# One change to the opening of a two-layer mixer kernel: order of the first loads, roots on ScalarE, turned copies on VectorE, second tile's c and h in parts

**Profile.** The page is one execution under the profiler, slowest core; times in us unless marked ns, Lnnn a source line. Parts: engine busy times, 40 slices in busy tenths (PEclk is TensorE's granted clock), DMA queues, the critical chain, the costliest instruction groups (busy, mean ns, idle before and its releaser), DMA issues.

```text
span 476.6 us, 9731 instructions; the slowest of 8 cores (475.6 to 476.6 us)
## 1 busy us (share of the span) xinstructions
PE 465.5 (98%) x2690; PEld 255.3 (54%) x2690; DVE 332.1 (70%) x495; ACT 202.8 (43%) x438; POOL 194.0 (41%) x358
## 2 busy tenths in 40 slices
PE   6999999999999999999999999999999999999995
PEld 4755665555554444555555565555555444455552
DVE  2565677868766776876667788767677577666766
ACT  5753444544434442654444434334443433333335
POOL 3734334555624453453254335425543353231120
PEclk9999999999999999999999999999999999999998
DMA  7999996491100003233979377312221022101114
GB/s 214 163 154 207 221 173 106 111 263 25 24 2 23 22 14 76 30 67 63 158 123 146 67 138 124 62 56 70 86 69 45 22 66 68 45 1 45 45 45 177
DMA packets 37927, 43.09 MB, mean 90 GB/s; under 512 B 29137, under 2 KB 29265, under 8 KB 37362
## 3 DMA queue, kind: packets, MB, share of 16 engines
q0 software_dynamic: 4752, 17.04, 22.9%
q1 hardware_dynamic: 33122, 25.43, 19.8%
HBM read 44.23 MB, written 8.39 MB: 110 GB/s over the span
## 4 chain that ended last, share of the span: by engine, by line
PE 94%; ACT 2%; DMA 1%; issue 1%; DVE 1%; POOL 1%; DVEq 0%; SPq 0%; ACTq 0%; POOLq 0%
PE bank L640 69%; PE bank L734 23%; ACT squares L755 1%; DMA x_sb<-x_in 1%; PE bank L694 1%; POOL pre L1034 1%; DVE xt L864 1%; PE bank L656 0%; PE bank L713 0%; ACT xs L760 0%; PE bank L673 0%; DVE x_sb L984 0%; DVEq L551 0%; DVE og L972 0%; POOL pre L1031 0%
## 5 line engine op out<-in xcount | busy, mean ns | idle before, releaser
L640 PE MATMUL bank<-xs,win 128*128 128x384 bf16 (+5 forms) x1920 | 344.9, 337 | 0.6 <-ACT xs L760 0.6
L640 PEld LDWEIGHTS bank<-xs,win 128*128 128x128 bf16 x1920 | 186.7, 98 | 148.9 <-issue 1.2
L734 PE MATMUL bank<-wout,y 128*128 128x512 bf16 x504 | 117.6, 379 | 0.0
L1089 POOL TENSOR_TENSOR y<-c,sz 128x384 bf16<-128x384 f32 (+2 forms) x40 | 43.7, 1093 | 152.4 <-DVE c L895 134.7
L734 PEld LDWEIGHTS bank<-wout,y 128*128 128x128 bf16 x504 | 49.3, 98 | 55.0
L963 DVE TENSOR_TENSOR og<-bank,gpost 128x512 f32<-128x512 f32 x63 | 43.0, 687 | 50.0 <-ACT squares L817 49.5
L778 ACT ACTIVATE c<-ch,par_sb 128x384 f32<-128x384 f32 (+2 forms) x40 | 29.2, 730 | 103.8 <-DVE ch L877 103.8
L817 ACT ACTIVATE squares<-bank 128x512 bf16<-128x512 f32 x63 | 37.5, 595 | 82.9 <-PE bank L734 82.7
L888 DVE SCALAR_TENSOR_TENSOR c<-ch,par_sb,c 128x384 f32<-128x384 f32 (+2 forms) x80 | 51.5, 644 | 21.0 <-ACT c L778 16.8
L864 DVE SCALAR_TENSOR_TENSOR xt<-x_sb,pre,gpre 128x1024 bf16<-128x1024 f32 x32 | 41.0, 1281 | 10.1 <-POOL pre L1034 9.1
L800 ACT ACTIVATE sz<-bank 128x384 f32<-128x384 f32 (+2 forms) x80 | 39.5, 503 | 15.5 <-PE bank L640 15.4
(11 more groups left out here) (66 smaller groups left out, 232.4 us busy)
## 6 DMA issues: line engine op xcount, KB each, us to landing
x_sb<-x_in SPq DMA_DIRECT2D x16, 512.0 KB, 9.6
o<-x_sb SPq DMA_DIRECT2D x15, 512.0 KB, 2.6
win<-w_in POOLq DMA_DIRECT2D x7, 768.0 KB, 13.2
wout<-w_out POOLq DMA_DIRECT2D x4, 1024.0 KB, 23.4
win<-w_in POOLq DMA_DIRECT2D x7, 512.0 KB, 8.6
win<-w_in POOLq DMA_DIRECT2D x5, 256.0 KB, 6.9
og<-w_u POOLq DMA_DIRECT2D x4, 256.0 KB, 10.2
gpost<-gains SPq DMA_DIRECT2D x2, 512.0 KB, 14.1
```

Source lines behind the costliest of these rows:

```text
L640: mm = e.matmul(b[:, f:w], lhsT=win_sb[j][:, q, k, :], rhs=xs_of(l, i)[:, k, f:w], start=(k == 0), stop=(k == KC - 1))
L734: mm = e.matmul(bank[0:rows, :], lhsT=y_of(l, i)[:, k, at:at + rows], rhs=wout_sb[:, h, k, :], start=(k == order[0]), stop=(k == order[-1]))
L1089: e.tensor_tensor(out=y_of(l, i)[:, b, fo:w], in0=c_sb[n % 2][:, fo:w], in1=sz_sb[z % 3][:, fo:w], op=ALU.mult).then_inc(ya_done, 1)
```

**Timings so far.**

| | before |
|---|---|
| median of 3 runs | 478.53 us (478.4 to 479.51) |
| the profiled execution's own time | 478.12 us |
| its span, slowest core (cores: 475.6 to 476.6) | 476.6 us |
| PE busy | 465.5 us (98%) |
| DVE, ACT, POOL busy | 332.1, 202.8, 194.0 us |
| chain that ended last, by engine | PE 94%, ACT 2%, DMA 1%, DVE 1%, POOL 1% |
| granted TensorE clock, mean by core | 0.996 to 0.999 |

**Reference program.**

```python
hn = rmsnorm(x, pre_norm[l])
proj = einsum('bsd,dc->bsc', hn, w_in[l])       # 3072 columns
b_a, c_a, h_a, z_a, u_b, z_b = six slices of 512
y_a = b_a * causal_depthwise_conv3(c_a * h_a, conv_w[l], conv_b[l]) * silu(z_a)
y_b = multiscale_pool(u_b, w_pool[l], pool_scale[l]) * silu(z_b)
out = einsum('bsc,cd->bsd', concat([y_a, y_b]), w_out[l])
x = x + rmsnorm(out, post_norm[l])
```

**Change tried.** In the first two tiles of layer 0 the root moves from GpSimd's power to ScalarE's Ln and Exp, in line behind the squares (the new PR branch); ScalarE loads the table of Ln at the start and that of Silu in a new stage WS. Six of the seven turned parts of those tiles are copied to xs by VectorE. The row of gains is asked for on ScalarE's queue, the parameters behind the x of both tiles. GpSimd asks for the c and h chunks of the first weights once the halo part is there, for z, the rest of the first block's weights once the fourth part is there. New stages HC and HH do the c and h projections of the second tile for its first and second part alone, and AC and AH of that tile then do only the third. AZ and AB of the first block come ahead of the second tile's AC, BU and BZ behind it, and the taps (AT) stand behind the TR stages. The WM counts differ: 24, 10, 16, 12, 24 become 20, 8, 14, 8, 4, and 8 behind the first AC.

```diff
@@ -70,6 +70,11 @@
 
 
 def by_pe(l, i):
+
+    return l == 0 and i < 2
+
+
+def root_before(l, i):
 
     return l == 0 and i < 2
 
@@ -193,40 +198,39 @@
     def first_block():
 
         group(("AC", 0, 0, 0))
-        put(("TR", 0, 0, 1))
+        put(("WM", 0, 8, 0), ("XT", 0, 0, 1), ("TR", 0, 0, 1), ("PQ", 0, 1, 1), ("PR", 0, 1, 1), ("XT", 0, 1, 1))
         group(("AH", 0, 0, 0))
-        put(("TR", 0, 1, 1), ("WP", 0, 0, 0), ("WP", 0, 0, 1), ("AT", 0, 0, 0))
-        group(("BZ", 0, 0, 0))
-        put(("TR", 0, 2, 1))
+        put(("PQ", 0, 2, 1), ("PR", 0, 2, 1), ("WS", 0, 0, 0), ("HC", 0, 0, 1), ("HH", 0, 0, 1))
+        group(("AZ", 0, 0, 0))
+        put(("TR", 0, 1, 1), ("XT", 0, 2, 1), ("HC", 0, 1, 1), ("HH", 0, 1, 1))
+        put(("WP", 0, 0, 0), ("WP", 0, 0, 1), ("TR", 0, 2, 1), ("AT", 0, 0, 0))
+        group(("AB", 0, 0, 0))
+        group(("AC", 0, 0, 1))
+        group(("AH", 0, 0, 1))
+        put(("AT", 0, 0, 1))
+        group(("AZ", 0, 0, 1))
         group(("BU", 0, 0, 0))
         put(*[("UH",) + b for b in following.pop(0)])
-        group(("AC", 0, 0, 1))
-        group(("AH", 0, 0, 1))
+        group(("BZ", 0, 0, 0))
         group(("BP", 0, 0, 0))
-        put(("AT", 0, 0, 1))
         group(("BU", 0, 0, 1))
+        put(*[("UH",) + b for b in following.pop(0)])
+        group(("AB", 0, 0, 1))
+        put(("WP", 0, 1, 0), ("WP", 0, 1, 1))
         group(("BZ", 0, 0, 1))
-        group(("AZ", 0, 0, 0))
-        put(*[("UH",) + b for b in following.pop(0)])
         group(("BP", 0, 0, 1))
-        group(("AZ", 0, 0, 1))
-        put(("WP", 0, 1, 0), ("WP", 0, 1, 1))
-        group(("AB", 0, 0, 0))
-        group(("AB", 0, 0, 1))
 
     put(("LX", 0, 0, 0), ("LX", 0, 0, 1), ("UH",) + blocks[0])
-    put(("GB", 0, 0, 0), ("WM", 0, 24, 0))
+    put(("GB", 0, 0, 0), ("WM", 0, 20, 0))
     early(1, 0)
     early(0, 0)
-    put(("LQ", 0, Q_C, 0), ("LQ", 0, Q_H, 0))
+    put(("LQ", 0, Q_C, 0), ("LQ", 0, Q_H, 0), ("LQ", 0, Q_Z, 0), ("LU", 0, 0, 0), ("LP", 0, 0, 0), ("LQ", 0, Q_B, 0),
+        ("LQ", 0, Q_ZB, 0))
+    put(("TR", 0, 1, 0), ("WM", 0, 8, 0))
     early(2, 0)
+    put(("TR", 0, 0, 0), ("WM", 0, 14, 0))
     early(3, 0)
-    put(("TR", 0, 1, 0), ("WM", 0, 10, 0), ("TR", 0, 0, 0), ("WM", 0, 16, 0), ("LU", 0, 0, 0), ("LP", 0, 0, 0))
-    early(0, 1)
-    put(("TR", 0, 2, 0), ("WM", 0, 12, 0), ("TR", 0, 3, 0), ("WM", 0, 24, 0), ("LQ", 0, Q_ZB, 0))
-    early(1, 1)
-    put(("LQ", 0, Q_Z, 0), ("LQ", 0, Q_B, 0))
-    early(2, 1)
+    put(("TR", 0, 2, 0), ("WM", 0, 8, 0), ("TR", 0, 3, 0), ("PQ", 0, 0, 1), ("PR", 0, 0, 1), ("WM", 0, 4, 0))
     put(("LU", 0, 1, 0), ("LP", 0, 1, 0), ("LW", 0, 1, 0))
     due.append([7, ("LU", 0, 2, 0)])
     due.append([8, ("LW", 0, 2, 0)])
@@ -300,7 +304,9 @@
     nSilu = count("AZ", "BZ")
     nPQ = count("PQ")
     nXT = count("XT")
-    nTR = count("TR")
+    turned_by_dve = [("TR", 0, 1, 0), ("TR", 0, 0, 0), ("TR", 0, len(PARTS[0]) - 1, 0), ("TR", 0, 0, 1), ("TR", 0, 1, 1), ("TR", 0, 2, 1)]
+    nTR = {s: n + 1 for n, s in enumerate(s for s in plan if s[0] == "TR" and s not in turned_by_dve)}
+    nPR = {s: n + 1 for n, s in enumerate(s for s in plan if s[0] == "PR" and not root_before(s[1], s[3]))}
     nWP = count("WP")
     nLU = count("LU")
     nOM, total = {}, 0
@@ -327,6 +333,8 @@
     opening = {}
     for s in projected:
         opening.setdefault((s[1], s[3]), s)
+    split = (projected[0],)
+    pieced = {("AC", 0, 0, 1): "HC", ("AH", 0, 0, 1): "HH"}
     nG = {s: n + 1 for n, s in enumerate(groups)}
     NB = 8
     NPRE, NPOST = len(nPQ), len(nOR)
@@ -358,6 +366,7 @@
         ones_sb = sb("ones", [128, 128], BF16)
         ident_sb = sb("ident", [128, 128], BF16)
         power_sb = sb("power", [128, 1], F32)
+        eps_sb = sb("eps", [128, 1], F32)
         corr_sb = sb("corr", [128, 16], F32)
         c_sb = [sb(f"c{i}", [128, W], F32) for i in range(2)]
         ch_sb = [sb(f"ch{i}", [128, CH + W], F32) for i in range(2)]
@@ -405,6 +414,10 @@
         pre_rstd = sem("pre_rstd")
         xt_done = sem("xt_done")
         xs_copied = sem("xs_copied")
+        xs_copied_dve = sem("xs_copied_dve")
+        eps_set = sem("eps_set")
+        pre_ln = sem("pre_ln")
+        pre_rstd_act = sem("pre_rstd_act")
         om_summed = sem("om_summed")
         og_done = sem("og_done")
         post_mean = sem("post_mean")
@@ -528,6 +541,10 @@
 
             return (d_wut, 16 * (j + 1)) if l > 0 else (d_wut0[j], 16)
 
+        def copied_by(s):
+
+            return (xs_copied_dve, turned_by_dve.index(s) + 1) if s in turned_by_dve else (xs_copied, nTR[s])
+
         def wait_drained(e, s):
 
             kind, l, b, i = s
@@ -544,7 +561,7 @@
             elif kind == "WP":
                 e.wait_ge(*map_copied(l, b, i))
             elif kind == "TR":
-                e.wait_ge(xs_copied, nTR[s])
+                e.wait_ge(*copied_by(s))
             else:
                 e.wait_ge(og_done, nOM[s])
 
@@ -557,13 +574,11 @@
                     if kind == "LX":
                         if i == 2:
                             e.wait_ge(d_wa[1], 16)
-                        if i == 0:
-                            e.dma_start(out=grow_of, in_=gains[0, 0, 0:1, :]).then_inc(d_grow, 16)
                         for p in ((1, 0, 2, 3) if i == 0 else range(len(PARTS[i]))):
                             slot = PARTS[i][p][2]
                             at = 0 if slot is None else HALO + SUB * slot
                             e.dma_start(out=x_of(p, i), in_=x_in[at:at + PARTS[i][p][1], :]).then_inc(d_x[i][p], 16)
-                        if i == 0:
+                        if i == 1:
                             e.dma_start(out=par_sb[:], in_=par[:, :]).then_inc(d_par, 16)
                     elif kind == "LG" and p == 0:
                         e.wait_ge(xt_done, max(nXT[t] for t in turned if t[1] == l - 1))
@@ -616,30 +631,45 @@
                 def wait_part(l, p, i):
 
                     if by_pe(l, i):
-                        e.wait_ge(xs_copied, nTR[("TR", l, p, i)])
+                        e.wait_ge(*copied_by(("TR", l, p, i)))
                     else:
                         e.wait_ge(*turn_of(("XT", l, p, i)))
 
                 def project(s, q):
                     l, j, i = s[1:]
-                    if s == opening[(l, i)]:
-                        for p in range(len(PARTS[i]) - (s == projected[0])):
+                    if s in pieced:
+                        wait_part(l, len(PARTS[i]) - 1, i)
+                    elif s == opening[(l, i)]:
+                        for p in range(len(PARTS[i]) - (s in split)):
                             wait_part(l, p, i)
                     weights(l, j, q)
                     b = free_bank(s)
                     w = WIDTHS[i]
                     f = first_in(l, j, i) if q == Q_U else {Q_C: first_conv, Q_H: first_conv}.get(q, first_out)(l, i)
-                    if s == projected[0]:
+                    if s in split:
                         last = PARTS[i][-1][0]
                         for k in range(KC):
                             e.matmul(b[:, f:last], lhsT=win_sb[j][:, q, k, :], rhs=xs_of(l, i)[:, k, f:last],
                                      start=(k == 0), stop=(k == KC - 1))
                         wait_part(l, len(PARTS[i]) - 1, i)
                         f = last
+                    elif s in pieced:
+                        f = PARTS[i][-1][0]
                     for k in range(KC):
                         mm = e.matmul(b[:, f:w], lhsT=win_sb[j][:, q, k, :], rhs=xs_of(l, i)[:, k, f:w],
                                       start=(k == 0), stop=(k == KC - 1))
                     mm.then_inc(group_done, 1)
+
+                def piece(s, q, p):
+
+                    l, j, i = s[1:]
+                    wait_part(l, p, i)
+                    weights(l, j, q)
+                    b = free_bank(s)
+                    at, rows, _ = PARTS[i][p]
+                    for k in range(KC):
+                        e.matmul(b[:, at:at + rows], lhsT=win_sb[j][:, q, k, :], rhs=xs_of(l, i)[:, k, at:at + rows],
+                                 start=(k == 0), stop=(k == KC - 1))
 
                 e.wait_ge(ones_set, 1)
                 e.wait_ge(ident_set, 1)
@@ -673,6 +703,10 @@
                             mm = e.matmul(bank[0:rows, 0:QUART], lhsT=y_of(l, i)[:, k, at:at + rows],
                                           rhs=wout_sb[:, 1, k, cols], start=(k == 0), stop=(k == KC - 1))
                         mm.then_inc(group_done, 1)
+                    elif kind == "HC":
+                        piece(("AC", l, 0, i), Q_C, b)
+                    elif kind == "HH":
+                        piece(("AH", l, 0, i), Q_H, b)
                     elif kind == "AC":
                         project(s, Q_C)
                     elif kind == "AH":
@@ -738,8 +772,9 @@
 
             @block.scalar
             def _(e):
```

(36 more changed lines are left out.)

**Predicted.** It took TensorE to bound the kernel, without a gap from 27.46 us: 2.1 us gained in the opening less 2.5 us lost behind it made 0.4 us slower, yet it forecast 478.4 us, between 476.5 and 480.2 us.

**Outcome.** Change in run time: +0.28%.

The changed kernel takes 480.03 us in the median of 20 runs, against 478.53 us before, also in 20 runs. The ratio is 1.0028, with a 95% interval of 1.0022 to 1.0035: slower by 1.3 us by the ratio, by 1.5 us by the medians. Its profiled execution took 479.55 us with a span of 478.0 us on the slowest core. The cores spread more than before: 475.7 to 478.0 us, where they were 475.6 to 476.6.

A forecast was written before the change was run, and what follows sets the result against it.

The forecast's parts named there:

- the first projection ends 2.1 us earlier, at 17.9 us: In the opening on TensorE: the first projection ends at 17.9 us instead of about 20.0, 2.1 us earlier.
- the fourth XT: In the opening, ahead of the first projection: the fourth XT is there at 15.3 us, against 15.44 before.
- I estimate no new wait: In the opening's loads: chunks asked for earlier share the DMA with the second tile's x; no new wait, little slack.
- 4.1 us of idle time and new warming behind the first projection, 2.5 more than before: TensorE behind the first projection: waits, small gaps and 0.45 us of new warming total 4.1 us, 2.5 more than before.
- The wait ahead of the h piece: Second tile on TensorE: 1.4 us, as its bank waits for the first h product, behind an XT on VectorE.
- that ahead of the second c piece: Second tile on TensorE: 1.3 us between the second turned part and its c piece, which stands right behind it.
- The 0.7 us ahead of the second tile's first transposes: TensorE behind the first projection: a 0.7 us wait for the second tile's first XT.
- the head's gain: In the opening, up to the first projection's end: 2.1 us gained.
- The way to the other side: First block: VectorE free where counted blocked, two 1.3 us waits vanish, 476.4 us; chance of faster by over 0.3% 0.34.

**Why the prediction was wrong.**

The prediction said 478.4 us, within 476.5 to 480.2, a little faster, with slower by over 0.3% the least likely at 0.25. The time was 480.03 us, inside the range; the ratio of 1.0028 (1.0022 to 1.0035) is still in the likeliest band, within 0.3%, but it is a clear move to slower.

**The cause of the outcome.** Two things together: more waiting behind the first projection, and on some core a lost clock. First, TensorE waits more behind the first projection than the earlier start gives: that projection starts at 16.43 us in the mean of the cores and not 17.97, but from there to the same later point TensorE takes 34.43 us and not 32.08. The best single sign is the h piece of the second tile (the new stage that does the h projection of one part alone), which waited 0.7 to 1.9 us for the first product c*h, made on VectorE behind an XT. With that product ahead of the XT, and nothing else changed, the wait was 0.4 us, the stretch 0.9 us shorter on the mean of the cores, and the mean core span 476.12 us, under the 476.44 of the kernel before beside it; the median was 479.50 us, as in 8 of its 9 runs the slowest core had a mean clock under 0.9965. The rest of the 2.35 us lost there is read from rows and not shown by a run: 1.2 us of waiting for the second turned part ahead of its c piece and 0.45 us of new warming matmuls, on every core.

Nor is it all a matter of order: with the first block in the old order behind the new opening the stretch was still 34.2 us, spent in waits for loads, and the median 478.75 us.

Second, the shorter runs of warming matmuls no longer cover late loads, and some core loses its clock. With only the counts of before put back, the executions whose slowest core had a mean clock under 0.9965 went from 11 of 19 to 1 of 11, and the median was 479.34 us against 479.98, a gain that is itself not clear of the noise. The metric is the slowest of eight cores, so one such core is enough. The changed kernel's own profiled execution shows no fall of the clock in its opening; that it comes from there is read from the profiles of five kernels that share its thin warming, where 1 to 6 cores fall between 14 and 30 us, and from this run, where none does. Both repairs together were not run, and how far their gains add is open.

**Predicted: the first projection ends 2.1 us earlier, at 17.9 us.** This term was too large. On the side of x the prediction was even too slow: the fourth XT ended at 14.8 us and not 15.3, and VectorE's copy of a turned part takes 0.69 us, not 1.1, so xs was complete at 16.4 us on the slowest core. But the group behind the projection follows at 19.16 us there, where it was 20.03 us before: 0.9 us earlier, as the projection waited 2.0 us for the c chunk.

**Predicted: "I estimate no new wait" from chunks of weights and x sharing the DMA.** This is the step that failed most. Seven of eight cores waited 0.2 to 2.0 us for the c chunk ahead of the first projection. On the slowest core it was asked for at 8.11 us and landed 9.54 us later; before, on the one core where the chain of waits shows it, it was asked for at 9.93 and landed after 7.88 us. Between these two cores, asking 1.8 us earlier brought it 0.2 us sooner. The Trainium skill says of this ("DMA: Bandwidth & Descriptors", Queues, rings and completion order) that each DMA engine round-robins between the queue rows for which it has work, a packet at a time. The trace agrees as far as it goes: it does not show the turns, but with both queues at work, at a DMA share of 0.97 to 1.12 from 5 to 24 us, both kinds of load took longer to land. On the slowest core the x loads asked for in the first 30 us took 8.7 us to land in the median, 7.9 before, and the five loads of c, h, z, b and zb weights 10.5 us, 6.9 before; part of this is their own queue, as the changed kernel asks for all five, and for more, within 6 us. Asked for later, behind the third part of x as before the change, the chunk came later again, the first projection started at 17.73 us in the mean, and the kernel took 481.37 us, so the early request is right by itself, and only worth less than its lead.

**Predicted: 4.1 us of idle time and new warming behind the first projection, 2.5 more than before.** This held: 2.35 us were measured in the mean. The wait ahead of the h piece was 1.9 us on the slowest core (predicted 1.4), that ahead of the second c piece 1.2 (1.3), and the reason for both was as told. The 0.7 us ahead of the second tile's first transposes was not there on that core and at most 0.5 on the others; the longer wait at the h piece makes up for it, as that piece starts a fixed time behind the first projection. Copies faster than I took them did not help, since XT itself came late: on ScalarE the squares of its part stand behind the copy of c.

**The sum and the number.** The terms, 2.1 us gained and 2.5 lost, gave 0.4 us slower, that is 478.9 us, but the prediction gave 478.4 us and put more chance on faster (0.34) than on slower (0.25). The number did not follow the prediction's own sum. With the head's gain at 0.86 us, as measured on the latest core, in place of 2.1, the same sum gives 1.6 us slower. The way to the other side that it named, VectorE free so that two waits of 1.3 us vanish, did not come: both waits were there on every core. Its 476.4 us also lay under the stated range.

**The clock was left out.** The prediction priced the 8 new warming matmuls and did not ask what the 20 taken away right ahead of the first projection, and the 12 earlier ones, had covered. With the counts put back the median fell by 0.6 us, less than its noise allows to be sure of, and the slow clocks went. The Trainium skill states ("TensorE: Matmul & The Clock Gate", Part 1) that the gate's trace events show two settings only, and, of a kernel's start, that the number of slow matmuls differs between runs of the same kernel. The rows agree on the first: where the clock falls it stands at 0.50 in windows that lie wholly in the fall. On the second they show the like between cores of one execution: with the c and h pieces left out, one core waited 1.9 us for the c chunk and kept its clock, and another waited 1.7 us and lost it (0.54 and 0.61 in the next windows of 2 us).

**What to carry to other kernels.**

In an opening that is fed by loads, a stage that starts earlier is worth only what the next arrivals allow: look on every core at what comes second, since the metric takes the latest. Before new work is put on TensorE between two waits, ask which bank it needs and behind what that bank's reader stands in its own engine's order. Warming matmuls that look like waste may be what keeps the clock through a late load; count the executions in which a core loses its clock, not only the median.

**What the runs showed that I had not expected.**

The stretch of 34.43 us agreed to 0.02 us on eight cores that had started it up to 2.28 us apart. Their waits differed (0.7 to 1.9 us ahead of the h piece), yet the h piece started 6.13 to 6.14 us behind the first projection on all eight. On the slowest core the chain between the two runs through the copy of c and the squares on ScalarE, then XT and the product on VectorE, so a wait of TensorE's for a load or for the first XT, in that time, is covered by it.

In the experiments' profiles a fall of TensorE's granted clock from 1.00 to 0.50, for about 3 to 7 us, came in or right behind a wait of 1.3 to 3.7 us in the first 25 us, but waits of 1.9 and 2.0 us also passed without one. In the profiled execution of the kernel before, the recorded clock falls only in the last 5 us.

VectorE copies a turned part (128x1024, bf16) from its bank in 0.69 us, ScalarE in 1.02 us, the latter in both kernels.

Eight transposes take 1.01 us at 9.43 us and 0.61 us at 13.14 us in the changed kernel, though the windows give a granted clock of 1.00 for both, and in the kernel before they still take 1.01 us at 14.94 us. So a recorded clock of 1.00 this early does not show full speed; the length of the matmuls does.
